# Gate matmuls placed behind the transposes in the steps of an attention loop

## The edit

In each turn of TensorE's loop the gate steps are issued between the transposes of step p and the value matmuls of step p-1, and no longer behind the scores of step p+2. The instructions are the same, and no semaphore and no other engine's order is changed.

```diff
             for p in range(N_PAIRS):
 
                 transposes(p)
+                for g, k in gate_steps(p):
+                    gate_step(g, k)
                 if p:
                     outputs(p - 1)
                 if p + 2 < N_PAIRS:
                     scores(p + 2)
-                for g, k in gate_steps(p):
-                    gate_step(g, k)
             outputs(N_PAIRS - 1)
```

## What the kernel has to compute

```python
h = modulate(rmsnorm(x, g_attn), sh1, sc1)
qa, ka, va, qb, kb, vb, ga, gb = split(h @ w_in)      # ga, gb: the gates, 1024 columns each
# mixer A: window of +-128 tokens plus context keys plus a sink; mixer B: 8 x 16 neighbourhood plus context keys
p = softmax(concat([s_loc, s_ctx, s_sink], axis=-1))  # mixer B: without the sink, with a position bias
y = p_loc @ v_loc + p_ctx @ v_ctx
merge = (sigmoid(ga) * (ya @ w_out_a) + sigmoid(gb) * (yb @ w_out_b)) @ w_o
x = x + gt1 * merge
x = x + gt2 * swiglu(modulate(rmsnorm(x, g_ffn), sh2, sc2), w_gate, w_up, w_down)
```

## Baseline

| | |
|---|---|
| time, median of 3 runs | 971.81 us (970.55 to 976.81) |
| profiled execution: its time, its span | 972.76 us, 970.8 us |
| TensorE (PE) busy | 948.5 us, 98% |
| VectorE (DVE) busy | 493.0 us, 51% |
| ScalarE (ACT) busy | 356.2 us, 37% |
| chain that ended last, share by engine | PE 91%, DVE 3%, ACT 2%, DMA 2% |
| mean granted TensorE clock | 0.995 of full speed |

### One profiled run, no edit

How to read it: one execution, slowest core, us unless ns; L and a number is a source line. 1 busy time by engine, 2 the same in 40 slices (tenths; PEclk the granted TensorE clock), 3 DMA queues, 4 the chain that set the end, 5 groups by cost and what they waited for, 6 DMA issues and landing times.

```text
span 970.8 us, 16382 instructions
## 1 busy us (share of the span) xinstructions
PE 948.5 (98%) x6613; PEld 893.2 (92%) x6613; DVE 493.0 (51%) x898; ACT 356.2 (37%) x675; POOL 2.8 (0%) x8
## 2 busy tenths in 40 slices
PE   5999999999999999999999999999999999999998
PEld 4688888778888999999989999999999999999998
DVE  3667988898687552324466233232323333333332
ACT  4663355666676422222257232211222221122220
POOL 0000000000000000000000000000000000000000
PEclk8999999999999999999999999999999999999999
DMA  9754432622452123321122212132221213222221
GB/s 366 311 210 153 151 120 98 217 94 70 154 168 90 65 78 120 131 85 65 45 68 85 87 65 86 44 106 69 74 78 65 86 46 107 66 86 66 67 83 68
DMA packets 33066, 104.23 MB, mean 107 GB/s; under 512 B 3696, under 2 KB 8944, under 8 KB 31856
## 3 DMA queue, kind: packets, MB, share of 16 engines
q1 hardware_dynamic: 32288, 102.64, 30.6%
q10 hardware_dynamic: 720, 0.77, 0.2%
HBM read 99.07 MB, written 4.33 MB: 107 GB/s over the span
## 4 chain that ended last, share of the span: by engine, by line
PE 91%; DVE 3%; ACT 2%; DMA 2%; SPq 1%; issue 1%; ACTq 0%; DVEq 0%
PE ps L1280 65%; PE ps L1376 13%; PE ps L1584 4%; PE ps L1502 3%; PE ps L1476 2%; PE ps L1487 2%; PE ps L1329 1%; DMA x<-x_t 1%; ACT scr L547 1%; PE ps L1400 1%; DMA x<-w_ada 1%; SPq L466 1%; DVE scr L922 1%; DVE scr L1073 0%; ACT h_hi L551 0%
## 5 line engine op out<-in xcount | busy, mean ns | idle before, releaser
L535 ACT ACTIVATE w_hi<-stage 128x1024 fp32r<-128x1024 f32 x118 | 124.5, 1060 | 312.1 <-PE ps L1280 269.3
L886 DVE TENSOR_TENSOR w_lo<-stage,w_hi 128x1024 fp32r<-128x1024 f32 x118 | 144.4, 1224 | 172.5 <-ACT w_hi L535 169.5
L1280 PE MATMUL ps<-h_hi,w_hi 128*128 128x320 f32 x896 | 208.4, 314 | 0.7 <-ACT scr L709 0.4
L1280 PE MATMUL ps<-h_lo,w_hi 128*128 128x320 f32 x896 | 204.2, 309 | 0.0
L1280 PE MATMUL ps<-h_hi,w_lo 128*128 128x320 f32 x896 | 204.0, 309 | 0.0
L1280 PEld LDWEIGHTS ps<-h_hi,w_hi 128*128 128x128 f32 x896 | 148.2, 188 | 10.9 <-issue 9.0
L1280 PEld LDWEIGHTS ps<-h_hi,w_lo 128*128 128x128 f32 x896 | 149.9, 188 | 0.0
L1280 PEld LDWEIGHTS ps<-h_lo,w_hi 128*128 128x128 f32 x896 | 149.7, 188 | 0.0
L1280 PE MATMUL ps<-y_lo,w_hi 128*128 128x320 f32 x480 | 109.4, 309 | 0.0
L1280 PE MATMUL ps<-y_hi,w_lo 128*128 128x320 f32 x480 | 109.4, 309 | 0.0
L1280 PE MATMUL ps<-y_hi,w_hi 128*128 128x320 f32 x480 | 109.3, 309 | 0.0
(11 more groups left out here) (166 smaller groups left out, 1159.3 us busy)
## 6 DMA issues: line engine op xcount, KB each, us to landing
stage<-w_main SPq DMA_DIRECT2D x118, 512.0 KB, 3.5
x<-w_ada SPq DMA_DIRECT2D x23, 512.0 KB, 4.6
qk<-w_ada SPq DMA_DIRECT2D x7, 1024.0 KB, 13.0
bb<-rpb SPq DMA_DIRECT2D x16, 256.0 KB, 4.1
qk<-w_ada SPq DMA_DIRECT2D x5, 512.0 KB, 3.8
x<-x_t SPq DMA_DIRECT2D x1, 2560.0 KB, 11.0
y_t<-x SPq DMA_DIRECT2D x8, 320.0 KB, 2.2
vf<-w_ada SPq DMA_DIRECT2D x4, 512.0 KB, 4.0
```

What stands on the lines that cost most here:

```text
L535: act.activation(w_hi[:, slot, :], stage[:, slot, :], ACT.Copy).then_inc(hi_done, 1)
L886: dve.tensor_tensor(w_lo[:, slot, :], stage[:, slot, :], w_hi[:, slot, :].bitcast(F32), ALU.subtract).then_inc(lo_done, 1)
L1280: ins = pe.matmul(out[:, half, :], wt[:, w_slot, w], rt[:, rk, half * TH:(half + 1) * TH], start=start and n == 0, stop=stop and n == 2)
```

## Forecast, written ahead of the run

The prediction took TensorE to bound the kernel in the attention loop, with no work added or removed. It summed 972 + 16 (copies) + 8.5 (gate tile) + 3 (softmax chains, weight splits) = 999 us, range 985 to 1012.

## Timing with the edit

The edit cost 2.5% of the run time.

The changed kernel takes 996.72 us (median of 4 runs, 993.85 to 999.37), against 971.34 us in the runs beside it. By the means of the runs it takes 1.0248 times as long, with a 95% interval of 1.022 to 1.0276. The profiled execution took 997.86 us, with a span of 995.9 us.

A forecast was written before the change was run, and what follows sets the result against it.

The forecast's parts named there:

- The bound: Attention loop: TensorE bounds the kernel; its transposes waited only 1.2 us for VectorE's probabilities, not at all for ScalarE's copies.
- The copies: Transposes wait for ScalarE's copies of transposed probabilities, now covered only by scores: 0.4 us average over 39 turns, 16 us.
- The gate tile: The next gate tile, in the same PSUM slot, stalls for ScalarE's read: 1.4 us, six times, 8.5 us.
- The rest: Softmax chains have one gate step less to hide in, weight splits delay some ScalarE copies: 3 us more by estimate.
- The other side: TensorE's gaps of about 0.2 us between matmul kinds vanish in 40 turns, copies stay hidden: 966 us; within 1%: 0.07.
- the four terms of its sum: Forecast time: 972 us, plus 16 for copies, 8.5 for gate tile stalls, 3 for softmax chains and weight splits.

## Afterwards

### Why the prediction was right

The forecast was 999 us, 985 to 1012, and slower; the kernel took 996.72 us instead of 971.34.

The main cause: the change left TensorE's next transposes, and the next gate tile, to wait for work of ScalarE that the gate matmuls had hidden or that had been over in time. No work was added. In the attention loop the waits of the transposes' weight loads for ScalarE's copies rose from 1.3 to 25.7 us, and the waits for ScalarE's read of an ended gate tile from one of 0.4 us to six of 8.9 us in all; the loop took 25.3 us longer, the span 25.1 us. With the copies given a second buffer and the gate read moved ahead of the exponentials, the new order took 973.01 us, 1.0011 (0.9995 to 1.0028) times the old by the means of the runs.

The steps of the forecast, each with what the runs showed:

- The bound. The forecast held that TensorE sets the end in the loop and waited for almost nothing there, so that any new hole in it is paid in full. The loop's growth of 25.3 us is the span's within 0.2 us.
- The copies: 0.4 us a turn, 16 us. A copy of step p's transposed probabilities can start only when the value matmuls of step p-1 are over, and the next transposes wait for it; with the gate matmuls moved ahead, only the scores are left to cover it. The wait is 25.7 us; less the 1.3 us of before and the 9.0 us that the switch from scores to gate matmuls cost in the old order, it is 15.4 us (12.6 us by the matmuls' own queue, against none before). Given a second buffer for the transposed probabilities and nothing else, so that a copy need not wait for the last value matmuls, the loop was 9.7 us shorter; the same buffer did nothing in the old order (971.36 us), so the cost belongs to the new place of the gate matmuls and not to the copies as such. The Trainium skill bears on how long a copy is: the page "ScalarE: Activation LUTs" (section "What ACT_TABLE_LOAD costs") gives 186 ns + 0.833 ns per element for an activation without a pointer operand and an overlap of 93 ns for back-to-back ones, by which two of 512 columns would take 1.13 us (an estimate); the trace of the kernel before has 1.09 us for such a pair of copies.
- The gate tile: 1.4 us six times, 8.5 us. ScalarE reads an ended gate tile behind the copies and the exponentials, and the next tile uses the same PSUM slot; in the new order its matmuls come before the scores, not behind them. The six waits came to 8.9 us. That 1.4 us, read from a single turn, stood for all six is partly luck: they ran from 0.73 to 2.38 us, and in the longest ScalarE's exponentials had first waited 1.46 us for VectorE. With the read moved ahead of the exponentials and nothing else the kernel took 987.39 us, 9.3 us less.
- The rest: 3 us for a shorter softmax chain and for copies delayed by weight splits. The chain's part of this term was too large: the wait for VectorE's probabilities grew by 0.7 us only; the part of the weight splits no run measures by itself. What the forecast hadn't named was TensorE's clock, which fell to half speed (1.2 of 2.4 GHz) for some 3.4 us after each of the two longest gate waits. Moving the gate read shortened the loop by 11.1 us, of which 8.7 us were waits; the same turns, timed without those waits, were 1.5 and 0.8 us shorter at the clock that then stayed full, which is the rest. That a term of 3 us stood where the clock cost 2.4 us is luck.
- The other side (966 us, if the gaps between kinds of matmul vanished and the copies were hidden) didn't come about. The gaps ahead of the value matmuls stayed, 48 of them before and after (8.3 us, then 10.0), and the gap behind the scores only moved from the gate matmuls to the transposes: with the second buffer alone, when the copies no longer covered it, 7.2 us of it showed again. By the forecast's own figures, 40 gaps of 0.2 us, this side would have given 964 us and not 966, and the four terms of its sum add up to 999.5 us.

The terms are not wholly additive. The copies' 15.4 us, the gate reads' 8.9 us and the clock's 2.4 us come to 26.7 us, 1.4 us more than the loop grew by, and with the second buffer alone the gate waits grew by 2.3 us. That kernel took 990.78 us, 4.8 us of it from a later start of the loop, as the clock was low for longer ahead of it; the moved gate matmuls, which come later, don't explain that, and its cause is open.

### What to carry to other kernels

In this loop, work that needs nothing of its neighbours was worth most right ahead of the instruction whose input comes latest. Before such a filler is moved, list for each neighbour what it waits for, and how much of that wait the filler covers in its old and its new place. A filler has dependences of its own, too: here the next tile needs its PSUM slot read by an engine that works in program order, so where the tile ends and begins in a turn must fit where that engine reads it. What stands ahead of that read can itself be waiting for a third engine. If the new order is wanted for another reason, a second buffer and an earlier read gave back all but 1.8 us of the loop.

### What the runs showed of the hardware

Two idle stretches of TensorE of 2.18 and 2.38 us, in a loop that otherwise kept it busy, were each followed by a granted clock of 0.50 for some 3.4 us, which began 0.2 us after work had begun again in the one case and 1.8 us in the other. In the kernel with the second buffer alone two waits, of 2.42 and 2.38 us, were followed by the same. Waits of up to 1.86 us in these two loops had no such effect, and with the gate read moved ahead, which took the long waits away, the clock was 1.00 in the whole loop. The Trainium skill's page "TensorE: Matmul & The Clock Gate" (section "What's actually happening") names the two states, 1.2 and 2.4 GHz; the matmuls agree, as the last pieces of the scores took 1.06 us at 246.07 and 0.60 us in other turns. So a wait on TensorE can cost more than its own length, here by 1.5 and 0.8 us. Only one run of each kernel is traced; the fastest of the changed kernel (993.85 us) had a mean granted clock of 0.997 where the traced one had 0.990, so these stretches need not be the same in every run.
